# Moving table copies, a scaling step and part of a depthwise convolution in the odd layer of a two-layer backbone

**Profiler page.** One profiled execution on the slowest core, in us unless ns is written; L12 is line 12 of the kernel. 1 busy time (PEld: TensorE's weight loads), 2 busy tenths in 40 slices (PEclk: granted clock), 3 DMA queues, 4 the chain that ended last, 5 costly groups with the idle time before them and its releaser, 6 DMA issues. The chain is left out here.

```text
span 3073.8 us, 31336 instructions
## 1 busy us (share of the span) xinstructions
PE 2371.0 (77%) x10473; PEld 1751.4 (57%) x10474; DVE 1573.2 (51%) x2093; ACT 984.7 (32%) x1304; POOL 601.2 (20%) x598
## 2 busy tenths in 40 slices
PE   5499888899872799999922764875997846999980
PEld 0278655565650588888701553663665735888770
DVE  2255562443423556656445335994674234576754
ACT  1122242334320545445301221112553114465640
POOL 0133302111112100000012652220312321000002
PEclk9999989899995899999955886887998977999995
DMA  9211145311108567766297685455772254687936
GB/s 385 89 42 42 36 147 209 110 38 55 50 37 249 212 228 275 289 232 225 106 361 272 211 233 146 123 138 156 206 186 80 103 183 176 242 307 280 335 150 232
DMA packets 325627, 551.31 MB, mean 179 GB/s; under 512 B 124189, under 2 KB 168715, under 8 KB 319372
## 3 DMA queue, kind: packets, MB, share of 16 engines
q1 hardware_dynamic: 269856, 416.39, 40.7%
q0 software_dynamic: 26032, 85.59, 8.0%
q10 hardware_dynamic: 29628, 47.93, 4.4%
HBM read 438.00 MB, written 126.51 MB: 184 GB/s over the span
## 5 line engine op out<-in xcount | busy, mean ns | idle before, releaser
L2606 DVE TENSOR_TENSOR ex_gu_lo<-mw_gu,ex_gu_hi 128x2048 fp32r<-128x2048 f32 x128 | 287.4, 2288 | 80.0 <-ACT ex_gu_hi L2526 79.5
L2526 ACT ACTIVATE ex_gu_hi<-mw_gu 128x2048 fp32r<-128x2048 f32 x128 | 237.5, 1911 | 123.7 <-DVE ex_y L2653 116.5
L1636 PE MATMUL at_ps_o<-at_pT,at_v_one 128*128 128x512 f32 x336 | 178.0, 611 | 9.4 <-ACT at_total L1416 9.2
L2684 PE MATMUL ex_ps_g<-ex_gu_hi,ex_xT_hi 128*128 128x512 f32 x408 | 169.7, 416 | 9.1 <-issue 5.9
L2501 POOL TENSOR_TENSOR ex_at<-ex_slots,ex_nil 128x1 int32<-128x1 int32 x53 | 16.8, 317 | 804.0 <-PE ex_ps_x L2678 798.8
L2684 PE MATMUL ex_ps_y<-ex_d_hi,ex_hT_hi 128*128 128x512 f32 x408 | 166.3, 408 | 9.1 <-DVE ex_d_lo L2606 7.7
L2606 DVE TENSOR_TENSOR ex_d_lo<-mw_d,ex_d_hi 128x2048 fp32r<-128x2048 f32 x64 | 143.8, 2288 | 53.5 <-ACT ex_d_hi L2526 53.5
L1406 ACT ACTIVATE at_pT<-at_ps_s 128x512 f32<-128x512 f32 x168 | 99.6, 595 | 210.3 <-PE at_ps_s L1629 210.3
L2684 PE MATMUL ex_ps_g<-ex_gu_lo,ex_xT_hi 128*128 128x512 f32 x408 | 164.6, 404 | 0.0
L2684 PE MATMUL ex_ps_g<-ex_gu_hi,ex_xT_lo 128*128 128x512 f32 x408 | 164.5, 403 | 0.0
L2684 PE MATMUL ex_ps_y<-ex_d_lo,ex_hT_hi 128*128 128x512 f32 x408 | 161.7, 396 | 0.0
(11 more groups left out here) (461 smaller groups left out, 5700.9 us busy)
## 6 DMA issues: line engine op xcount, KB each, us to landing
mw_gu<-in_moe_w_gate SPq DMA_DIRECT2D x32, 2048.0 KB, 10.7
mw_gu<-in_moe_w_up SPq DMA_DIRECT2D x32, 2048.0 KB, 15.7
mw_d<-in_moe_w_down SPq DMA_DIRECT2D x32, 2048.0 KB
y_d<-ex_y ACTq DMA_DIRECT2D x51, 512.0 KB
mod_mod_w<-in_ada_w SPq DMA_DIRECT2D x24, 1024.0 KB, 10.9
y_d<-at_zero POOLq DMA_DIRECT2D x36, 512.0 KB, 4.9
co_mod_w<-in_ada_w SPq DMA_DIRECT2D x16, 1024.0 KB, 15.2
edge_d<-rows_d SPq DMA_DIRECT2D x64, 160.0 KB, 4.0
```

Of the source, the lines that this page charges most:

```text
L1636: nc.tensor.matmul(ps_o[:, :], v_one[:, kt, g:g + 2, :].rearrange("p a d -> p (a d)"), pT[u % 3][:, :], start=(u == plan.first[i, g]), sto ...
L2526: nc.scalar.activation(dst, src, ACT.Copy).then_inc(sem, 1)
L2606: sub = lambda dst, a, b, sem: nc.vector.tensor_tensor(dst, a, as_f32(b), ALU.subtract).then_inc(sem, 1)
L2684: mm = nc.tensor.matmul(out, a[:, c, :], b[:, c, cols], start=(c == 0 and j == 0), stop=(c == chunks - 1 and j == 2))
```

**Old kernel.**

| what | before |
|---|---|
| busy over the whole span: PE / DVE / ACT / POOL | 2371.0 / 1573.2 / 984.7 / 601.2 us |
| first stage, period from tile to tile (two starts of the same ScalarE copy: 1795.52, 1816.00) | 20.5 us |
| between the stages: last table copies of the first are issued 1855.38 to 1856.7, the second begins | 1857.96 us |
| v weights: first rounded on ScalarE, last split done on GpSimd | 1864.99, 1883.95 us |
| second stage, period (VectorE's reduction of two tiles: 1945.74, 1969.75) | 24.0 us |
| TensorE in 1949.4:1953.2 (before a q product): busy, granted clock | 0.00 us, 0.80 |
| TensorE in 1953.2:1961.9 (q product and transposes): busy, granted clock | 8.61 us, 0.69 |
| TensorE in 1967.9:1973.3 (v product of 24 matmuls): busy, granted clock | 5.36 us, 1.00 |
| ScalarE in the second stage: v copied at 1949.30, next work at 1961.93, idle between | 12.04 us |
| end of the convolution on VectorE | 2076.9 us |

**Reference program.**

```python
h_lat = rms_norm(x_lat, norm1_g[l]) * (1.0 + sc1) + sh1      # and the same for the context
p_lat, p_ctx = h_lat @ w_in, h_ctx @ w_in
# neighbourhood attention: q, k = rms_norm per head; the bias is indexed by row and column distance
bias = rpb_cols[:, ridx - ri + NA_MAX_ROWS - 1]              # laid out as "tables" in DRAM by the kernel
# convolution module, 512 channels
y = a * jax.nn.sigmoid(g)
y = conv_general_dilated(y, dw[:, None, :], padding=15 on both sides, feature_group_count=512) + dw_b
d_lat = jax.nn.silu(layer_norm(y, ln_g, ln_b))
```

**Modification.** Three things. The table copies move from SyncE's queue to ScalarE's, and are cut differently: 5 after each of the tiles 5 to 8 of the first stage (20 in all), 9 in each tile of the second, behind the copy of v. In the first stage VectorE scales the next tile ahead of the gated product instead of behind it. In the second stage tokens 512 to 1023 of channel block 0 are convolved by 31 matmuls on TensorE with diagonal tap matrices (6 in tile 2, 5 in each of tiles 3 to 7, at the start of the tile); VectorE's steps of block 0 cover tokens 0 to 511 alone. The gains are loaded ahead of the v weights, and VectorE waits for them after its first eight steps.

```diff
-    def copy_tables(self, sp, k, o, a, b):
+    def copy_tables(self, eng, k, a, b):
-        for dst, src in self.tables(k, o)[a:b]:
-            sp.dma_start(dst, src).then_inc(self.tables_out, 16)
+        for dst, src in (self.tables(k, 0) + self.tables(k, 1))[a:b]:
+            eng.dma_start(dst, src).then_inc(self.tables_out, 16)
...
# project_tiles, sync
-                    if i >= 5:
-                        o.copy_tables(sp, k, 0, 10 * (i - 5), 10 * (i - 4))
# project_tiles, scalar, end of tile i
+                    if i == 5:
+                        for p in range(2):
+                            act.wait_ge(R[f"out{p}"], 16 * NP // 2)
+                    if 5 <= i < 9:
+                        o.copy_tables(act, k, 5 * (i - 5), 5 * (i - 4))
# project_tiles, vector
                     if i + 1 < NT:
                         ns.mean(dve, i + 1)
+                        ns.scale(dve, i + 1)
                     if 0 < i <= LT:
...
                         nc.vector.tensor_tensor(y[:, :], ps_a[:, :], sg[:, :], ALU.mult).then_inc(S["y_ready"], 1)
-                    if i + 1 < NT:
-                        ns.scale(dve, i + 1)
...
# project_heads
+    DIAG = {2: 6, 3: 5, 4: 5, 5: 5, 6: 5, 7: 5}
...
                 load(0)
+                for n, src in enumerate((q_norm, k_norm)):
+                    sp.dma_start(gains[:, n, :], src.partition_broadcast(P)).then_inc(S["gains_in"], 16)
                 for c in range(KD):
...
-                for n, src in enumerate((q_norm, k_norm)):
-                    sp.dma_start(gains[:, n, :], src.partition_broadcast(P)).then_inc(S["gains_in"], 16)
                 for j in range(NT):
...
-                    o.copy_tables(sp, k, 1, 5 * j, 5 * j + 5)
# scalar
+                def take(q):
+                    act.wait_ge(S["prod_full"], 1)
+                    nc.scalar.activation(acc[:, q, :], ps_c[:, :], ACT.Identity, bias=o.cols[:, 0, 0:1]).then_inc(S["prod_done"], 1)
...
                 for j in range(NT):
+                    if j == 7:
+                        take(1)
...
                     nc.scalar.activation(v[:, :], ps_v[:, :], ACT.Copy).then_inc(S["v_copied"], 1)
+                    o.copy_tables(act, k, 20 + 9 * j, 29 + 9 * j)
# gpsimd, in tile 0
+                        nc.gpsimd.tensor_tensor(diag[:, :, :], bc(k.ident[:, :], 1, CONV), bc(o.taps[:, 0, :], 2, P), ALU.mult
+                                                ).then_inc(S["diag_ready"], 1)
# vector
-                        src = o.yT[:, c, t:t + SEQ].rearrange("p (q t) -> p q t", q=NQ)
+                        n = NQ if c else 1
+                        dst, src = acc[:, 2 * c:2 * c + n, :], o.yT[:, c, t:t + n * QT].rearrange("p (q t) -> p q t", q=n)
...
-                dve.wait_ge(S["gains_in"], 32)
                 convolve(8)
+                dve.wait_ge(S["gains_in"], 32)
# tensor
+                def convolve(n):
+                    for q, t in diag_steps[done[0]:done[0] + n]:
+                        if t == 0:
+                            pe.wait_ge(S["diag_ready"], 1)
+                        mm = nc.tensor.matmul(ps_c[:, :], diag[:, t, :], o.yT[:, 0, q * QT + t:q * QT + t + QT], start=(t == 0),
+                                              stop=(t == CONV - 1), skip_group_check=True)
...
+                    pe.wait_ge(S["prod_done"], 1)
...
                 for j in range(NT):
+                    convolve(DIAG.get(j, 0))
                     pe.wait_ge(h_in[j % 2], 32 * (j // 2 + 1))
```

More of the change, by code:

```diff
@@ L768, in _ @@
                         o.w_qk.load(sp, 2 * i + 2, 2 * i + 4)
-                    if i == 5:
-                        for p in range(2):
-                            sp.wait_ge(R[f"out{p}"], 16 * NP // 2)
-                    if i >= 5:
-                        o.copy_tables(sp, k, 0, 10 * (i - 5), 10 * (i - 4))
                 for p in range(2):
@@ L920, in project_heads @@
         qk = ph.sb("qk", [P, 2 * BW])
+        diag = ph.sb("diag", [P, CONV, P])
         csq = ph.sb("csq", [P, CC, QT])
@@ L928, in project_heads @@
             "gains_in gemm_q gemm_k gemm_v sq_done sums_done stat_done r_done qk_done q_ready k_ready v_copied kT_full kT_hi kT_done "
-            "qT_full qT_hi qT_done head_out wv_hi wv_lo consts conv_done mu_full centred squared "
+            "qT_full qT_hi qT_done head_out wv_hi wv_lo consts diag_ready conv_done prod_full prod_done mu_full centred squared "
             "var_full var_ready root_done normed silu_done stored").split()}
@@ L943, in per_head @@
             return ap.rearrange("p (h d) -> p h d", d=HD)
-        def both(c):
-            return acc[:, 2 * c:2 * c + 2, :]
         def part(q):
@@ L1061, in _ @@
                                                 ).then_inc(S["q_ready"], 1)
+                    if j == 0:
+                        nc.gpsimd.tensor_tensor(diag[:, :, :], bc(k.ident[:, :], 1, CONV), bc(o.taps[:, 0, :], 2, P), ALU.mult
+                                                ).then_inc(S["diag_ready"], 1)
             @block.vector
@@ L1070, in convolve @@
                     for t, c in steps[done[0]:done[0] + n]:
-                        src = o.yT[:, c, t:t + SEQ].rearrange("p (q t) -> p q t", q=NQ)
+                        n = NQ if c else 1
+                        dst, src = acc[:, 2 * c:2 * c + n, :], o.yT[:, c, t:t + n * QT].rearrange("p (q t) -> p q t", q=n)
                         if t == 0:
-                            ins = nc.vector.tensor_scalar(both(c), src, o.taps[:, c, 0:1], o.cols[:, 0, c:c + 1], ALU.mult, ALU.add)
+                            ins = nc.vector.tensor_scalar(dst, src, o.taps[:, c, 0:1], o.cols[:, 0, c:c + 1], ALU.mult, ALU.add)
                         else:
                             dve.wait_ge(S["conv_done"], done[0] - CC + 1)
-                            ins = nc.vector.scalar_tensor_tensor(both(c), src, o.taps[:, c, t:t + 1], both(c), ALU.mult, ALU.add)
+                            ins = nc.vector.scalar_tensor_tensor(dst, src, o.taps[:, c, t:t + 1], dst, ALU.mult, ALU.add)
                         ins.then_inc(S["conv_done"], 1)
@@ L1091, in norm @@
                     nc.vector.tensor_tensor(part(q), part(q), bc(var[:, q, :], 1, CC), ALU.mult).then_inc(S["normed"], 1)
+                convolve(8)
                 dve.wait_ge(S["gains_in"], 32)
-                convolve(8)
                 for j in range(NT):
@@ L1136, in _ @@
             def _(pe):
+                diag_steps = [(NQ - 1, t) for t in range(CONV)]
+                done = [0]
+                def convolve(n):
[4 more added lines that the diff above has]
+                                              stop=(t == CONV - 1), skip_group_check=True)
+                        if t == CONV - 1:
+                            mm.then_inc(S["prod_full"], 1)
+                        done[0] += 1
                 def product(out, j, w_hi, w_lo, a, by_chunk=False):
```

**Outcome.** About level: a run takes 0.36% less time than it did.

The changed kernel takes 3065.37 us (median of five, 3061.01 to 3067.87), the kernel before 3078.48 us (median of five in the same comparison). The medians are 13.1 us apart. The ratio of the two is put at 0.9964, with a 95% interval of 0.9952 to 0.9977: 0.36% less, some 11 us, between 7 and 15.

A forecast was written before the change was run, and what follows sets the result against it. The prediction took VectorE to bound the second stage and a loop through ScalarE's rounding, GpSimd's root and VectorE's scaling the first. Its terms, -15 - 16 - 4 - 2 + 11 = -26 us, gave 3052 us, range 3040 to 3067.

The forecast's parts named there:

- Thirteen convolution steps run under the loading of the v weights: Second stage, before the first reduction: with the gains' wait behind eight steps, 13 steps run under that loading, some 15 us.
- Half a block's steps on TensorE: Second stage, block 0: the other 27 steps shrink from 1.28 us to about 0.66 us, 16 us less on VectorE.
- TensorE's idle 4 us hold the diagonal matmuls and its clock stays up: Second stage: matmuls of 3.8 us a tile fill TensorE's idle 4 us and should keep its clock up in the q product.
- Copies on ScalarE's queue cost the first stage 11 us: First stage: five copies before ScalarE's rounding, 0.72 us each, 3.6 us a tile in three tiles, 11 us lost.
- the border of the stages gains 4: Between the stages: fewer copies in the way of stores and v weights save 4 us.
- Nine copies fit into ScalarE's idle time in the second stage: Second stage, each tile: nine copies, 6.5 us, fit into ScalarE's 12 us of idle time.
- The strongest rival: Copies stall on ScalarE's queue at 1.5 to 2.6 us each: about 3092 us; chance of a slower kernel 0.04.
- Scaling early gains 2 us: First stage, VectorE: scaling early saves what GpSimd's root allows, 0.25 us a tile, 2 us in all.
- first stage and border: First stage and its border with the second: 11 us lost to copies, 4 us gained at the border, 2 by scaling early.
- loading: Second stage, up to the first reduction: steps run under the loading of the v weights, 15 us less.
- tiles: Second stage, tiles: shorter block 0 steps on VectorE, 16 us less.

**Why the prediction was right in direction and wrong in size.**

The forecast was 3052 us (3040 to 3067), 26 us less; 3065.37 us were measured, 13 us less. The time lies in the range, but the gain is half of what was forecast. "Inside the trace" below is the distance from the first gated copy of the first stage to the store of the convolution's result, 408.5 us before and 395.3 after, in one execution each.

The main cause of the gain is VectorE, which sets the pace of the second stage: it no longer waits 37.5 us for the gains ahead of its convolution steps, and it has fewer of them to do. With the load of the gains and the wait for them moved alone the kernel took 3061.2 us beside 3074.0 (10.5 us less inside the trace), which is as fast as the whole change. With TensorE's share of the convolution taken out of the change it took 3071.46 us (9.3 us more inside the trace). The main cause of the shortfall is one instruction: GpSimd's building of the diagonal matrices shuts VectorE out. It took 6.0 us of the 12.8 that are missing inside the trace, by what came back when ScalarE built them. Another 1.4 us went to half steps that cost more than was forecast, 3.6 to the first stage and the border (a scaling that cost where a gain was forecast, a border that gained less, copies somewhat cheaper than feared) and 2.6 to the loading of the v weights; 0.8 came back at the end. With the three repairs known from these runs together (copies back on SyncE's queue, matrices built by ScalarE, the old order of the scaling) the kernel was not run.

- **Thirteen convolution steps run under the loading of the v weights, 15 us.** Right in kind, 12.4 us in size, together with TensorE's share. VectorE is done early and waits 12.0 us for ScalarE, so the loading of the v weights is the bound now, and it takes a little longer than before (25.3 us to the last rounding, 24.0 before), as the gains are loaded ahead of it. With the reordering alone only 9.2 us came, since one split of a v weight (the computing of its low part) on GpSimd took 5.98 us and not 1.3, beside VectorE's unbroken run of steps.
- **Half a block's steps on TensorE, 16 us less on the bounding engine.** In the steady tiles the mechanism held: in tiles 2 to 6 the period fell from 24.0 to 21.6 us, 11.8 us in five tiles. In tiles 0 and 1 the expected gain turned into a loss of 3.3 us, and from the first reduction to that of tile 7 only 8.6 us came. The step that failed is one that the prediction never took: it listed TensorE's 31 matmuls and not GpSimd's instruction of 3968 columns that makes their weights. That takes 7.81 us, and a VectorE step beside it took 7.85 us instead of 1.28 and ended 1.1 us behind it. With the matrices made by ScalarE the same stretch is 6.0 us shorter; with them made by VectorE it is 6.5 us shorter, but the v weights come later and the reduction with them, 5.5 us. A smaller miss is the price of a half step: 0.66 us were forecast and 0.74 measured, so 27 of them save an estimated 14.5 us (27 times the 0.54 us between a whole step and a half) and not 16; 14.5 us is what the stretch lost with ScalarE building the matrices (168.0 to 153.5 us).
- **TensorE's idle 4 us hold the diagonal matmuls and its clock stays up.** Right: 3.9 us busy before the q product, which then runs at a granted clock of 1.00 where it had 0.69, and no wait for VectorE is left in the steady tiles.
- **Copies on ScalarE's queue cost the first stage 11 us, and the border of the stages gains 4.** The first is right: the three periods behind the copies grew from 20.5, 20.5 and 5.0 us to 24.0, 23.7 and 10.0, about 9.6 us of it by the copies. With all copies back on SyncE's queue the kernel took 3056.16 us, and the part up to the second stage was 7.2 us shorter; the rest of the 9.6 is the border, where SyncE then issues copies behind its last stores. That border gained 2.5 us in the change, not 4 (8.7 us before, 6.2 after, from the last split to the next stage).
- **Nine copies fit into ScalarE's idle time in the second stage.** Right for the steady tiles: the nine take 8.3 us of 9.6 idle (6.5 of 12 were forecast). The strongest rival was that the copies stall on this queue at 1.5 to 2.6 us each; they took 0.66 us in the median and 2.1 at most. The 3092 us given for that rival don't add up as they stand: the terms named for it (30 us in the first stage, 5 us in each of eight tiles, less the 15, 16, 4 and 2 us of gains) give about 3112.
- **Scaling early gains 2 us.** Wrong in sign. GpSimd's root, which the scaling needs, did allow 0.25 us a tile, but the scaling then overlaps more with GpSimd's next instruction, the 1.25 us addition for the rows of the bias tables, takes 1.75 us instead of 1.54, and ends no earlier, 1.8 us behind the root in both kernels. In the last gated tile the gated product waits 2.1 us behind it. With the old order back the first stage was 2.1 us shorter; the kernel took 3058.91 us, a time whose interval overlaps that of the change.

The Trainium skill bears on the first, second and last point. "SBUF — State Buffer", section "SBUF: two separate sides", calls the port pair that VectorE and GpSimd share an exclusive lock. It applies to a VectorE instruction in a two-port mode, or to one with two inputs in SBUF (as the convolution steps have) against a GpSimd instruction that reads SBUF: whichever starts first holds the pair to its end, and the other waits. The trace agrees where a VectorE step ends 1.1 us behind the 7.81 us of GpSimd. In the other direction the traces show more than one instruction's wait: GpSimd's splits of 5.98 and 8.83 us outlasted several VectorE steps of at most 1.3 us each.

The terms of the sum as forecast and as measured inside the traces: first stage and border +5 against +8.6, loading -15 against -12.4, tiles -16 against -8.6, rest 0 against -0.8; in all -26 against -13.2.

**What to carry to other kernels.**

List every new instruction of a change on every engine, also the one-off that prepares operands, and look what runs beside it. In this kernel VectorE and GpSimd had to be priced together, and moving the building from one to the other only moved the wait. ScalarE had idle time in the same stretch and was the place for it. A DMA issue costs its engine's time, here some 0.66 us each, so it belongs on an engine whose next instruction nobody waits for. Try the cheapest part of a change alone: here moving one load and one wait gave a kernel as fast as the whole change.

**What the runs showed of the hardware that was not expected.**

- A split on GpSimd, 1.28 us by itself, was held to the end of a run of VectorE steps. In three kernels VectorE's last nine steps ahead of the first reduction ran without a break, and the longest split on GpSimd took 5.98, 6.14 and 8.83 us and ended 1.1 us behind the run; in the four kernels where VectorE idled 0.5 to 0.9 us for the gains ahead of the last five, it took 2.3 us at most, and VectorE steps beside it 2.3 us. That the break makes the difference was not tried by itself; it stays open why the two engines take turns in one case and not in the other.
- The hold works both ways: one VectorE step of 1.28 us took 7.85 us beside GpSimd's instruction of 7.81 us and ended 1.1 us behind it, in each of the three kernels in which GpSimd builds the matrices.
- A scaling of 128x1024 on VectorE that takes 0.75 us alone takes 1.53 to 1.75 us beside an addition of 1.25 us on GpSimd.
